# Index dots of the second token tile in a row, and two matmul steps beside each round of the sample search

**Profiler page.** How to read it: one execution, slowest core, us unless ns; L and a number is a source line. 1 busy time by engine, 2 the same in 40 slices (tenths; PEclk the granted TensorE clock), 3 DMA queues, 4 the chain that set the end, 5 groups by cost and what they waited for, 6 DMA issues and landing times. The chain is left out here.

```text
span 1453.4 us, 26151 instructions
## 1 busy us (share of the span) xinstructions
PE 1341.3 (92%) x9828; PEld 1222.5 (84%) x9828; DVE 813.4 (56%) x1836; ACT 490.3 (34%) x977; POOL 201.1 (14%) x250
## 2 busy tenths in 40 slices
PE   5898977997999999999998978789899999999997
PEld 4775755797999999999977657559889999999997
DVE  2458777527655555823353687774476555566223
ACT  5322146534322222522352212664442222225231
POOL 1000464005000000110010025610230000000001
PEclk9999979999999999999999999799999999999998
DMA  8980112021332222372287001200222222222321
GB/s 318 230 136 0 37 41 88 1 88 45 102 101 87 87 97 90 142 265 105 82 127 124 30 30 47 62 28 30 87 72 89 87 94 94 87 98 81 119 84 60
DMA packets 51940, 133.28 MB, mean 92 GB/s; under 512 B 6559, under 2 KB 29951, under 8 KB 44783
## 3 DMA queue, kind: packets, MB, share of 16 engines
q1 hardware_dynamic: 48463, 115.33, 27.7%
q0 software_dynamic: 3392, 16.81, 3.3%
HBM read 119.94 MB, written 12.82 MB: 91 GB/s over the span
## 5 line engine op out<-in xcount | busy, mean ns | idle before, releaser
L932 PE MATMUL ps<-moR_r,W_r 128*128 128x260 f32 x1376 | 285.1, 283 | 0.0
L932 PEld LDWEIGHTS ps<-moR_r,W_r 128*128 128x128 f32 x1376 | 215.1, 188 | 0.0
L932 PE MATMUL ps<-hT_r,QZC_r 128*128 128x260 f32 x864 | 178.1, 283 | 0.0
L932 PE MATMUL ps<-moR_r,SQ_r 128*128 128x260 f32 x704 | 147.4, 284 | 2.4 <-DVE W_r L2221 2.4
L932 PE MATMUL ps<-hT_r,SQ_r 128*128 128x260 f32 x704 | 145.8, 281 | 0.0
L932 PE MATMUL ps<-moR_r,QZC_r 128*128 128x260 f32 x672 | 139.3, 284 | 1.0 <-DVE hT_r L2243 0.8
L932 PEld LDWEIGHTS ps<-hT_r,QZC_r 128*128 128x128 f32 x864 | 135.0, 188 | 0.0
L932 PEld LDWEIGHTS ps<-moR_r,SQ_r 128*128 128x128 f32 x704 | 110.8, 189 | 2.8 <-DVE W_r L2221 2.8
L932 PEld LDWEIGHTS ps<-hT_r,SQ_r 128*128 128x128 f32 x704 | 110.4, 188 | 0.0
L2315 DVE TENSOR_TENSOR SEL<-ps,rstd 128x520 f32<-128x520 f32 x44 | 30.8, 699 | 141.6 <-PE ps L932 137.6
L932 PEld LDWEIGHTS ps<-moR_r,QZC_r 128*128 128x128 f32 x672 | 105.3, 189 | 2.3 <-DVE hT_r L2243 2.3
(11 more groups left out here) (377 smaller groups left out, 3067.1 us busy)
## 6 DMA issues: line engine op xcount, KB each, us to landing
W<-in_w_gates SPq DMA_DIRECT2D x44, 512.0 KB, 3.4
W<-in_w_vals SPq DMA_DIRECT2D x44, 512.0 KB, 3.4
W<-in_w_downs SPq DMA_DIRECT2D x16, 1024.0 KB, 5.0
W<-in_w_pairs SPq DMA_DIRECT2D x12, 1024.0 KB, 5.9
yR<-pages_by_slot SPq DMA_DIRECT2D x16, 512.0 KB, 16.2
W<-in_w_outs SPq DMA_DIRECT2D x8, 1024.0 KB, 4.9
W<-in_w_downs SPq DMA_DIRECT2D x16, 384.0 KB, 6.2
pages_by_slot<-moR SPq DMA_DIRECT2D x4, 1024.0 KB, 5.9
```

The source lines that it names most:

```text
L932: last = mm(ps[:, banks[f], 0:HT], w(k), half(x(k), f), start=(k == 0 and n == 0), stop=(k == nk - 1 and n == 2))
```

**Starting point.**

| | before |
|---|---|
| median of 3 runs | 1455.95 us |
| profiled execution | 1455.18 us, span 1453.4 us, granted clock 0.972 |
| PE busy | 1341.3 us (92%) |
| DVE busy | 813.4 us (56%) |
| ACT busy | 490.3 us (34%) |
| POOL busy | 201.1 us (14%) |
| share of the chain that ended last | PE 36%, DVE 7%, issue 2%, ACT 1% |

**Reference program.**

```python
z = h @ w_in                                  # q, k, v, index q, index k, index weights, pooling input
q, k, v, qi, ki, wi, xp = split(z)            # q, k, qi, ki get a partial rotation
dots = einsum('bqhd,bld->bqhl', qi, ki) * 64 ** -0.5
s = einsum('bqhl,bqh->bql', relu(dots), wi) * 8 ** -0.5      # 8 index heads
_, sel = top_k(where(k_pos <= q_pos, s, -inf), 128)          # prompt: 128 keys of up to 512
_, sel = top_k(s, 256)                                       # sample: 256 keys of 2049 (paged cache)
a = softmax(q k_sel^T / 8) v_sel
m = pool_mixer(xp)                            # moving means of 2, 4, 8, 16 rows, times w_pool
x = x + rms_norm(concat(a, m) @ w_out)
```

**Patch.** On TensorE the eight dots of the second token tile (d 0 to 7) are issued with nothing between them; the projection tile that was beside them follows whole. From the ninth dot on two k steps (not one) follow each dot, and the first two query tiles are thus beside dots too. The scores by page follow dot 8 (not dot 10), and the search's first count follows dot 9. The last two query tiles have a count or pick after each four steps. ScalarE's copies out of PSUM move to match. VectorE does 15 rank steps beside the search, where it did 20, and the last rope is ahead of the second one-hot.

```diff
-SCORED = 10
+SCORED = 8
+RANKS = {15: 2, 16: 1, 17: 2, 18: 1, 19: 1}
+COPIED = {7: 1, 11: 2, 15: 3, 19: 4, 23: 5}
@@ TensorE
+                def tile_steps(g, c, u):
+                    def step(k):
+                        if k == 0:
+                            if u == 0:
+                                arrived(l, c)
+                            pe.wait_ge(*evac(l, g - 1))
+                        for f in range(2):
+                            last = mm(ps[:, 2 * (g % 2) + f, 0:HT], pair_w(c)[:, k, u * P:(u + 1) * P],
+                                      hT[:, k, f * HT:(f + 1) * HT], start=(k == 0), stop=(k == KD - 1))
+                        if k == KD - 1:
+                            last.then_inc(tile_done.sem, 1)
+                    return [lambda k=k: step(k) for k in range(KD)]
+                beside = [s for g in range(XP_T + 1, Q_T + 2) for s in tile_steps(g, 3 + (g - XP_T) // 2, g % 2)]
+                def next_steps(n):
+                    for _ in range(n):
+                        beside.pop(0)()
                 for d in range(24):
...
                     elif d == 8:
+                        next_steps(KD)
                         page_products()
...
-                    k = d % KD
-                    if k == 0:
-                        if t == 2:
-                            arrived(l, 4)
-                        pe.wait_ge(*evac(l, XP_T + t - 1))
-                    for f in range(2):
-                        last = mm(...)
-                    if k == KD - 1:
-                        last.then_inc(tile_done.sem, 1)
+                    if d >= 8:
+                        next_steps(2)
                     if d == SCORED:
                         scores_by_page()
                     elif d > SCORED:
                         counts.pop(0)()
-                for j in range(4):
-                    if j % 2 == 0:
-                        arrived(l, 5 + j // 2)
-                    pe.wait_ge(*evac(l, Q_T + j - 1))
-                    tile8(Q_T + j, 5 + j // 2, j % 2, extras=counts)
-                    if j >= 1:
-                        partner(3 + j)
+                for j in range(2):
+                    beside.extend(tile_steps(Q_T + 2 + j, 6, j))
+                    next_steps(4)
+                    counts.pop(0)()
+                    partner(4 + j)
+                    next_steps(4)
+                    counts.pop(0)()
+                partner(6)
+                counts.pop(0)()
                 partner(7)
@@ ScalarE
-                    if d % KD == KD - 1:
-                        xp_copy(1 + d // KD)
+                    if d in COPIED:
+                        if COPIED[d] < 4:
+                            xp_copy(COPIED[d])
+                        else:
+                            q_copy(COPIED[d], Q_T + COPIED[d] - 4)
...
-                for j in range(4):
-                    q_copy(4 + j, Q_T + j)
-                    if j == 2:
-                        keys_padded()
+                q_copy(6, Q_T + 2)
+                keys_padded()
+                q_copy(7, Q_T + 3)
@@ VectorE, for n, step in enumerate(steps)
                     if d < 24:
                         add_dots(d)
                         rank(1 if d >= 16 else 0)
-                    elif n < 19:
-                        rank(2)
-                    else:
-                        slots()
-                        hot_high()
+                    rank(RANKS.get(n, 0))
                     for j in ROPES.get(n, ()):
                         rope(j)
+                slots()
+                hot_high()
+                rope(7)
                 hot_low()
-                rope(7)
```

More of the change, by code:

```diff
@@ L1090, in layer @@
                        kiPad[h % 2][:, 0:P * (t + 1)], start=True, stop=True).then_inc(dot_mm.sem, 1)
-                    k = d % KD
-                    if k == 0:
-                        if t == 2:
-                            arrived(l, 4)
-                        pe.wait_ge(*evac(l, XP_T + t - 1))
-                    for f in range(2):
-                        last = mm(ps[:, 2 * (t % 2) + f, 0:HT], pair_w(3 + t // 2)[:, k, t % 2 * P:(t % 2 + 1) * P],
-                                  hT[:, k, f * HT:(f + 1) * HT], start=(k == 0), stop=(k == KD - 1))
-                    if k == KD - 1:
-                        last.then_inc(tile_done.sem, 1)
+                    if d >= 8:
+                        next_steps(2)
                     if d == SCORED:
```

**Estimate beforehand.** TensorE holds nearly all index-stretch work but waits for VectorE's search chain. Minus 8, plus 1.3, plus 3 and the last rope: attention about 4.5 us earlier; less 2 lost, net 2.5 to 3 per layer, 5.5 in both: 1450.5 us, range 1444.5 to 1456.

**After the run.** New time over old: 1.0035, so close to no change.

The changed kernel took 1460.9 us (median of 20 runs, 1457.27 to 1469.1), the kernel before 1457.09 us (20 runs): a ratio of 1.0035, 95% interval 1.0025 to 1.0045. It is slower by about a third of a per cent, where I had forecast 0.4% faster and a range that ended at 1456.

A forecast was written before the change was run, and what follows sets the result against it.

The forecast's parts named there:

- TensorE's waits in the search go: Search rounds, layer 0: two k steps fill TensorE to 2.96 us of a 3.0 us round, so 8 of 8.9 us idle goes.
- The row of dots costs 1.3 us: Start of the index stretch: eight dots in a row pass at ScalarE's pace, 0.6 us each against 0.43, plus 1.3 us.
- The tail behind the search waits 3 us more on VectorE: Behind the search: fewer k steps are left, so last picks and ropes wait on VectorE, an estimated plus 3 us.
- Attention begins 4.5 us earlier per layer: End of the index stretch: attention expected to begin about 4.5 us earlier in each layer.
- the last rope: Search tail: going ahead of the second one-hot (2.3 us) lets scores start sooner; VectorE's first masked score still follows both.
- Of the 4.1 us of rank steps moved into attention 2 us are lost: Attention units 10 to 14: five moved rank steps on VectorE, 2 of 4.1 us counted as lost.
- The way to the other side: Attention starts only 3 us earlier, all five rank steps cost 4.1 us: 1.1 us more per layer, 1458.2 us; slower chance 0.09.

**Why the prediction was wrong.**

**The main cause.** GpSimd's four window sums of the pooling mixer (3.69, 2.81, 2.14 and 1.27 us) start when the last pooling tile has been copied. The change does two steps of the pooling tiles per round, so that tile is copied at 136 us where it was at 153, and the sums fall into rounds of the search in which VectorE has a dot to add. VectorE's instructions with two inputs in SBUF stood still until a sum ended: a 0.22 us instruction took 3.24 us, a 0.75 us one 2.54, another 0.68, together 5.3 us more in each layer (in layer 1 with a fourth, of 1.00 us in place of 0.75), on the one chain that the search is. With the sums cut to 31 columns and nothing else altered the changed kernel took 1446.85 us, 0.9921 of the kernel before; the same cut in the kernel before left it where it was (1.0003). With all its work kept and the sums held back until the last dot was added, the changed kernel took 1455.18 us (0.9988) against 1459.3 to 1460.9. With the first sum done twice it took 1463.21 us (1.0048), and the first masked score came 2.4 to 2.65 us later.

The Trainium skill, "SBUF — State Buffer", section "Who interferes with whom", says that a VectorE instruction with two SBUF inputs contends with a GpSimd instruction that reads SBUF, and that the loser is blocked for the whole of the other's instruction. The trace agrees: the 3.24 us instruction ended 0.02 us after the sum that it met. The section also says that instructions with at most one SBUF input, outside the two-port modes, do not contend; in the kernel before MAX8 (0.56 us), MATCH_REPLACE8 (0.54 us) and the counting with an accumulator (0.22 us) ran beside the first sum at their usual lengths. In the changed kernel one instruction with a single SBUF input was held: a tensor_scalar of 128x128 int32 from SBUF to SBUF took 1.31 us beside GpSimd's 1.35 us subtraction, and 0.22 us in the kernel before.

**TensorE's waits in the search go: right but for the holds.** I had written that of 8.9 us of waits per layer (13 waits) 8 us would go, as two steps fill a round to 2.96 us. In the changed kernel 3.4 us are left, two waits in layer 0 and three in layer 1, all behind held instructions; with the sums short there are none.

**The row of dots costs 1.3 us: about right.** Eight dots in a row took 4.48 us, 0.56 each, where I estimated 0.6; that is 1.0 us over the 0.43 each before. The search's first count is even 1.3 us sooner after the first dot than before (32.3 against 33.6 us), as the search begins at the ninth dot.

**The tail behind the search waits 3 us more on VectorE: about right.** TensorE's waits for picks and ropes there (the longest ahead of the first attention scores) were 3.7 us in the kernel before, and 6.2 us in one profile of the changed kernel and 5.4 us in the other. In the same stretch VectorE's instructions were 3.0 us too long beside GpSimd's rope products and its subtraction, which I had not counted either.

**Attention begins 4.5 us earlier per layer: the step that failed.** It began 0.1 and 0.3 us earlier (first masked score 106.2 us after the first dot, against 106.3 and 106.5). With the sums short it began 5.4 and 5.6 us earlier. So the sum over TensorE, VectorE and the last rope was near, and what was missing from it is a term for GpSimd: the prediction put the cost of GpSimd's work at nothing, and did not ask what the end of the pooling tiles starts once they are done sooner. (The terms that it wrote out, 8 less 1.3 and 3, come to 3.7 us; the other 0.8 us, for the last rope, was not worked out.) The row that shows it was to be had in the trace of the kernel before: the three-column instruction that takes 0.22 us took 1.23 us at 158.87, beside the first sum.

**Of the 4.1 us of rank steps moved into attention 2 us are lost: too much, if anything.** Attention from the first masked score to its end took 90.9 and 91.3 us in one profile and 92.3 and 92.0 in another, against 90.3 and 91.1 before: 0.2 to 1.9 us more. With the steps back beside the search attention took 90.9 and 90.8 us and the tail was 2.0 us longer, and the time did not fall (1461.1 us).

**The way to the other side.** I named a tail that is one chain and rank steps that lie on VectorE's path, 1458.2 us. That the number is near the result is luck, as the mechanism is not what happened: attention took at most 2 us more, not 4.1, and attention began some 3 us later than that way had it, because of GpSimd's sums.

**What stays open.** In the first profile the two stretches from first dot to end of attention explain 0.5 us of a span that is 4.3 us longer, in the second 2.4 of 4.4 us. Of the rest, 1.1 and 1.3 us lie behind the last attention, in code that the change does not touch. A stretch there differs in clock. The windows of 10 us from 50 us behind the end of attention in layer 1, of the kernel before and of the two profiles of the changed kernel (us, busy times PE, PEld, DVE, ACT, POOL, then the granted clock, DMA share and GB/s):

```profile
1045.66:1055.66 10.00, 7.72 (x50) 7.23 (x51) 7.83 (x16) 5.46 (x14) 6.36 (x9) 0.85 0.18 67
```

```profile
1048.91:1058.91 10.00, 7.69 (x46) 7.41 (x47) 6.78 (x16) 4.85 (x13) 6.04 (x8) 0.66 0.17 68
```

```profile
1048.87:1058.87 10.00, 8.82 (x40) 8.55 (x41) 6.28 (x15) 4.86 (x13) 5.71 (x7) 0.52 0.17 68
```

TensorE did 50 matmuls there before and 46 and 40 after, and more of the stretch was at 1.2 GHz. This is no chance of one profile: the granted clock over a whole execution was 0.966 to 0.973 in the 44 runs of the kernel before that list it, and 0.956 to 0.969 in the 30 of the changed kernel, whose fastest run (1457.27 us) had 0.967 and whose slowest (1469.1 us) 0.958. With the sums short it was 0.968 to 0.973 again. What brings the lower clock about, and how much of the time it costs, no run here separates. So the holds by the sums are shown to be what took a gain of 10 us away; that the balance is a loss of some 4 us rather than nought is explained in part only. Nor does any run show what the holds in the tail cost in time.

**What to carry to other kernels.**

When a change makes one engine produce something earlier, look up who waits for it, and lay that engine's work over the chain at its new place; here GpSimd's sums moved 17 us forward onto a search whose rounds have no spare time. Before trusting a round's length, look through the trace for instructions longer than others of their form, and see what GpSimd was doing: a form that takes 0.22 us and once 1.23 us is a warning that costs nothing to find. Where a chain on VectorE is critical, run GpSimd's two-input work beside instructions of VectorE that were not held here (MAX8, MATCH_REPLACE8, the counting with an accumulator), or where TensorE is the slower side.

**What the runs showed of the hardware.**

- The length of the hold went by what was left of GpSimd's instruction, not by the size of what was held: three columns met a sum of 3.69 us with 3.22 us to go and lost 3.02 us, 512 columns met one of 2.81 us with 2.0 us to go and lost 1.79 us.
- GpSimd's instructions were longer too where they began during such an add of VectorE, but little: the third sum took 2.14 us in the changed kernel and 1.92 us in the kernel before, and with the first sum done twice the one behind it took 3.03 us in place of 2.81.
- A VectorE instruction with one SBUF input was held as well: the tensor_scalar of 128x128 int32 took 1.31 us beside a GpSimd subtraction, ending 0.1 us after it, and 0.22 us in the kernel before, where no such work ran beside it.
- After 2.60 us without a matmul and one round's sum and dot, TensorE's eight matmuls took 3.49 us, where they take 1.92; the granted clock was 0.52 there, the lower of its two levels, 1.2 GHz. It cost nothing, as VectorE was later still.
